# Square sums folded on VectorE, output rows gated by ScalarE, and a few waits moved, in a three-block transformer forward pass

**Trace summary.** How to read it: one execution, slowest core, us unless ns; L and a number is a source line. 1 busy time by engine, 2 the same in 40 slices (tenths; PEclk the granted TensorE clock), 3 DMA queues, 4 the chain that set the end, 5 groups by cost and what they waited for, 6 DMA issues and landing times. The chain is left out here.

```text
span 978.9 us, 19848 instructions
## 1 busy us (share of the span) xinstructions
PE 956.4 (98%) x7758; PEld 914.9 (93%) x7758; DVE 798.6 (82%) x1446; ACT 556.9 (57%) x1132; POOL 8.9 (1%) x24
## 2 busy tenths in 40 slices
PE   9989999999999999999999999999999999999997
PEld 6778779999999999978999999999998999999996
DVE  5768997898888777888799888877878968877776
ACT  3436875454444466575554444446667567776664
POOL 0101000000000000000000000000000000000000
PEclk9979999999999999999999999999999999999999
DMA  9976775798888756823489888876632546665631
GB/s 355 390 282 192 280 262 202 275 336 315 327 300 295 257 194 238 307 81 126 155 292 336 308 301 306 288 252 216 215 109 77 168 146 196 195 190 190 190 111 44
DMA packets 63228, 227.55 MB, mean 232 GB/s; under 512 B 7187, under 2 KB 7827, under 8 KB 63158
## 3 DMA queue, kind: packets, MB, share of 16 engines
q1 hardware_dynamic: 62102, 223.86, 65.5%
q0 software_dynamic: 768, 2.10, 0.8%
q10 hardware_dynamic: 288, 0.66, 0.2%
HBM read 225.01 MB, written 1.57 MB: 231 GB/s over the span
## 5 line engine op out<-in xcount | busy, mean ns | idle before, releaser
L2021 PE MATMUL bank<-hH,wH 128*128 128x258 f32 (+1 forms) x1520 | 438.2, 288 | 3.2 <-DVE hL L1364 1.6
L2022 PE MATMUL bank<-hL,wH 128*128 128x258 f32 (+1 forms) x1520 | 432.1, 284 | 0.0
L2023 PE MATMUL bank<-hH,wL 128*128 128x258 f32 (+1 forms) x1520 | 430.3, 283 | 0.0
L1317 DVE TENSOR_TENSOR wL<-raw,wH 128x1024 fp32r<-128x1024 f32 x264 | 320.9, 1221 | 16.6 <-ACT wH L797 14.9
L2021 PEld LDWEIGHTS bank<-hH,wH 128*128 128x128 f32 x1520 | 288.7, 190 | 9.9 <-issue 6.2
L2023 PEld LDWEIGHTS bank<-hH,wL 128*128 128x128 f32 x1520 | 290.0, 191 | 0.0
L2022 PEld LDWEIGHTS bank<-hL,wH 128*128 128x128 f32 x1520 | 289.5, 190 | 0.4
L797 ACT ACTIVATE wH<-raw 128x1024 fp32r<-128x1024 f32 x264 | 269.9, 1047 | 17.2 <-PE bank L2023 16.6
L2021 PE MATMUL bank<-aH,wH 128*128 128x256 f32 x592 | 168.2, 284 | 2.0 <-ACT pt L1038 1.8
L2023 PE MATMUL bank<-aH,wL 128*128 128x256 f32 x592 | 167.5, 283 | 0.0
L2022 PE MATMUL bank<-aL,wH 128*128 128x256 f32 x592 | 167.4, 283 | 0.0
(11 more groups left out here) (338 smaller groups left out, 1022.7 us busy)
## 6 DMA issues: line engine op xcount, KB each, us to landing
raw<-in_weights SPq DMA_DIRECT2D x264, 512.0 KB, 4.7
modbuf<-in_mods SPq DMA_DIRECT2D x129, 512.0 KB, 6.6
raw<-in_mods SPq DMA_DIRECT2D x10, 512.0 KB, 10.9
strips<-bias_table POOLq DMA_DIRECT2D x16, 128.0 KB, 6.2
strips<-in_mods SPq DMA_DIRECT2D x3, 512.0 KB, 15.0
modbuf<-in_weights SPq DMA_DIRECT2D x3, 512.0 KB, 14.2
x<-in_xT SPq DMA_DIRECT2D x2, 512.0 KB, 4.3
proj<-in_mods SPq DMA_DIRECT2D x2, 512.0 KB, 14.7
```

Source lines behind the costliest of these rows:

```text
L1317: V.tensor_tensor(wL[:, slot, :], raw[:, slot, :], wH[:, slot, :].bitcast(F32), ALU.subtract).then_inc(lo_ready[c], 1)
L2021: mm(out, lhs_h, rhs_h, start=start, stop=False, skip_group_check=True)
L2022: mm(out, lhs_h, rhs_l, start=False, stop=False, skip_group_check=True)
L2023: return mm(out, lhs_l, rhs_h, start=False, stop=stop, skip_group_check=True)
```

**Timings so far.**

- median of 3 runs: 978.06 us (977.02 to 979.84)
- the profiled execution: 980.7 us, its span 978.9 us
- TensorE matmuls busy: 956.4 us (98% of the span), 7758
- VectorE busy: 798.6 us (82%)
- ScalarE busy: 556.9 us (57%)
- granted TensorE clock, mean: 0.991
- granted clock in the passages at 155 to 172 and 672 to 689 us: 1.00
- granted clock from 30 to 60 us: 0.90

**Computes.**

```python
for layer in range(2):
    shift, scale, gate = split(c @ mod_w[layer, 0] + mod_b[layer, 0], 3)
    h = rms_norm(x, norm_w[layer, 0, 0]) * (1 + scale) + shift
    y = mixer_ab(h, ...) if layer == 0 else mixer_cd(h, ...)
    x = x + gate * rms_norm(y, norm_w[layer, 0, 1])
    shift, scale, gate = split(c @ mod_w[layer, 1] + mod_b[layer, 1], 3)
    h = rms_norm(x, norm_w[layer, 1, 0]) * (1 + scale) + shift
    g, u = split(h @ ffn_w_in[layer], 2);  y = (silu(g) * u) @ ffn_w_out[layer]
    x = x + gate * rms_norm(y, norm_w[layer, 1, 1])
# third block: x += gt1 * mixer(h1);  x += gt2 * conv_glu_ffn(h2);  out = rms_norm(x)
```

**Patch.** In passages B0/A1 to B3/A4 the input norm's squares are no longer summed by six matmuls inside and behind `first_pair`: VectorE adds them to one tile (`fold`), and one matmul (`folded_sum`) sums that tile, five eighths into the third weight unit. ScalarE multiplies the output rows by gate and norm weight (`weighted_row`), three rows ahead of the root, three behind it and two behind the first square; VectorE then scales and adds two rows at a time. The split of the fifth unit of a phase moves from ahead of the passage behind it. In `ab` one modulation job moves behind the copy of the gates, projection 15 is taken ahead of two exponentials, and the first output unit (unit 16) takes its column tiles in another order, with a wait for each bank. Three of the four `keep_clock` runs fall from 18 to 16 matmuls, ScalarE's function tables are loaded ahead of use, one bank of the FFN changes, and some jobs come later. Cut: the renaming of the semaphore `weighted_rows`, the job pacing in `cd` and `sb`, and the order of the turns in `sb`.

```diff
         PAIRS = [(NORMS.index(name), b) for name in NORMS
-                 for b in {"A1": (2, 3), "A2": (2, 3), "A3": (2, 3), "A4": (2, 3), "A6": ()}.get(name, range(4))]
+                 for b in {"A1": (3,), "A2": (3,), "A3": (3,), "A4": (3,), "A6": ()}.get(name, range(4))]
...
         def gu_banks(phase, t):
-            return (bank[0] if phase != "f2" and t == 0 else bank[4 + t % 2]), bank[7 - t % 2]
+            return (bank[0] if phase != "f2" and t == 0 else bank[4 + t % 2]), (bank[1] if t == 1 else bank[7 - t % 2])
...
-        TAIL_JOBS = {16: 2, 17: 2, 18: 1, 19: 1, 20: 1, 21: 1}
+        TAIL_JOBS = {0: 1, 16: 2, 17: 2, 18: 2, 19: 1, 20: 1, 21: 1}
+        SUM_STEP = 5
-            return 2 if t < 16 else TAIL_JOBS[t]
+            return TAIL_JOBS.get(t, 2)
...
                     raw_square(a, b)
+                    if b == 0:
+                        for k in range(6, KT):
+                            weighted_row(a - 1, k)
                 split_upto(base + RING)
                 norm_rstd(n)
+            def weighted_row(i, k):
+                if k == 0:
+                    wait_mods(act, i, GATE)
+                nc.scalar.activation(tt[:, k, :], bank[(2 if i in (0, 2) else 0) + k // 2][:, (k % 2) * S:(k % 2 + 1) * S],
+                                     ACT.Copy, scale=gw1[:, i, k:k + 1]).then_inc(weighted_rows, 1)
             def norm_b(i, phase):
...
                 squares(n, lambda b: wait_y(act, phase, b), lambda b: bank[Y_BANK.get(phase, 0) + b][:, :])
-                if phase in ("f0", "f1"):
-                    nc.scalar.preload_act_table_set("natural_log_exp_and_others")
+                for k in range(3):
+                    weighted_row(i, k)
                 norm_rstd(n)
+                for k in range(3, 6):
+                    weighted_row(i, k)
             def take_proj(phase, e, dst, scale=1.0, func=ACT.Copy):
...
                                      scale=scale).then_inc(ucol_ready, 1)
+                if phase == "sb" and e == 0:
+                    nc.scalar.preload_act_table_set("gelu_apprx_tanh_and_others")
                 split_upto(BASE[phase] + min(e + 6, NUNITS[phase] + 5 if phase == "cd" else 16))
...
                     last.then_inc(col_ready, 1)
+                    if t == 0:
+                        nc.scalar.preload_act_table_set("silu_and_others")
                     act.wait_ge(col_ready, at(g0 + t + 1, 2))
...
                                              bias=fcol[:, t % 2, 0:1]).then_inc(silu_ready, 1)
+                        if t == FT - 1:
+                            nc.scalar.preload_act_table_set("natural_log_exp_and_others")
                         split_high(nxt, i)
...
                     shift_high(a)
-                    split_upto(base + 3 * FT + 5)
                 if norm is not None:
...
                     ab_take_pt(2 * s - 2)
+                if s == 8:
+                    ab_take(15)
                 if s < 12:
...
                 for e in AB_FILL[s]:
-                    if e < 16:
+                    if e < 15:
                         ab_take(e)
...
                 V.tensor_tensor(buf[:, 0:S], buf[:, 0:S], buf[:, S:2 * S], ALU.add).then_inc(pair_ready, 1)
+            def fold(n):
+                dve.wait_ge(sq_ready, 4 * n + 2)
+                chain.inc(V.tensor_tensor(sq[:, 0, :], sq[:, 0, :], sq[:, 1, :], ALU.add))
+                dve.wait_ge(sq_ready, 4 * n + 4)
+                link(V.tensor_tensor(pr[:, 0, :], pr[:, 0, :], pr[:, 1, :], ALU.add))
+                link(V.tensor_tensor(sq[:, 0, :], sq[:, 0, :], pr[:, 0, :], ALU.add))
+                V.tensor_tensor(sq[:, 0, 0:S], sq[:, 0, 0:S], sq[:, 0, S:2 * S], ALU.add).then_inc(pair_ready, 1)
             def norm_b(i, m, a, base):
...
                     add_pair(n, b)
-                wait_mods(dve, m, GATE)
                 wait_mods(dve, a, SCALE)
...
                 def scaled(b):
-                    chain.inc(V.tensor_tensor(tt[:, 2 * b:2 * b + 2, :],
-                                              bank[(2 if i in (0, 2) else 0) + b][:, :].rearrange("p (k s) -> p k s", k=2),
-                                              bcast(rstd[:, :].unsqueeze(1), [P, 2, S]), ALU.mult))
+                    dve.wait_ge(weighted_rows, KT * m + 2 * b + 2)
+                    rows = tt[:, 2 * b:2 * b + 2, :]
+                    chain.inc(V.tensor_tensor(rows, rows, bcast(rstd[:, :].unsqueeze(1), [P, 2, S]), ALU.mult))
                     done.append(chain.n)
...
                     dve.wait_ge(chain.sem, done[b])
-                    for k in range(2 * b, 2 * b + 2):
-                        V.scalar_tensor_tensor(out=x[:, k, :], in0=tt[:, k, :], scalar=gw1[:, m, k:k + 1],
-                                               in1=x[:, k, :], op0=ALU.mult, op1=ALU.add).then_inc(x_ready, 1)
+                    rows = slice(2 * b, 2 * b + 2)
+                    V.tensor_tensor(x[:, rows, :], tt[:, rows, :], x[:, rows, :], ALU.add).then_inc(x_ready, 2)
                     if b < 3:
...
                     raw_low(a, 2 * b + 1)
-                for b in (2, 3):
-                    add_pair(NORMS.index(f"A{a}"), b)
+                fold(NORMS.index(f"A{a}"))
                 split_upto(base + RING)
...
             split_upto(8)
-            jobs_upto(JOBS_END["start"] + 2)
+            jobs_upto(JOBS_END["start"] + 1)
             take("gates")
...
             link(V.reciprocal(gt[:, :, :].rearrange("p q n -> p (q n)"), small[:, 0:48]))
+            jobs_upto(JOBS_END["start"] + 2)
             dve.wait_ge(con_landed, 16)
...
                     sum_square(NORMS.index(name), b)
-            def project(phase, e):
+            def folded_sum(a):
+                n = NORMS.index(f"A{a}")
+                pe.wait_ge(rstd_ready, n)
+                pe.wait_ge(pair_ready, PAIRS.index((n, 3)) + 1)
+                mm(bank[6][:, 0:S], ones, squares_buffer(n, 0)[:, 0:S], start=True, stop=True,
+                   skip_group_check=True).then_inc(sq_used, 4)
+            def project(phase, e, inner=lambda: None):
                 p = BASE[phase] + e
...
                 for k in range(KT):
+                    if e == 2 and k == SUM_STEP:
+                        folded_sum(2 if phase == "cd" else 4)
+                    if k == KT // 2:
+                        inner()
                     last = three(out, H3[:, k], L3[:, k], hH[:, k], hL[:, k], k == 0, k == KT - 1)
...
                             last.then_inc(unit_used[(p0 + e) % 3], 1)
-                    if a >= 1 and k in (3, 5):
+                    if a == 5 and k in (3, 5):
                         sum_square(n, (k - 3) // 2)
-                if a >= 1:
+                if a == 5:
                     sum_square(n, 2)
...
                         unit_ready(p, i)
-                        if t == 1 and n == 1:
-                            pe.wait_ge(rstd_ready, NORMS.index(f"A{a}") + 1)
                         slot = p % RING
...
                         for k in range(KT):
+                            if phase != "f2" and t == 1 and n == 0 and k == SUM_STEP:
+                                folded_sum(a)
                             last = three(bk[:, 0:HW], H3[:, k], L3[:, k], hH[:, k], hL[:, k], k == 0, k == KT - 1)
...
                     slot = p % RING
-                    for m in range(KT):
+                    for m in (0, 1, 4, 5, 6, 7, 2, 3) if t == 0 else range(KT):
+                        if t == 0 and m == 2:
+                            pe.wait_ge(gu_scaled, g0 + 2)
                         out = bank[m // 2][:, (m % 2) * S:(m % 2 + 1) * S]
...
                 pe.wait_ge(fT_ready, kt + 1)
-                if kt == 0:
-                    pe.wait_ge(pt_ready, 16)
-                    pe.wait_ge(proj_done, 13)
                 high, low = (aH[:, kt, :], aL[:, kt, :]) if kt < 4 else (hH[:, kt - 4, 0:S], hL[:, kt - 4, 0:S])
...
                 for m in tiles:
+                    if kt == 0 and m % 2 == 0:
+                        pe.wait_ge(*((pt_ready, 15), (pt_ready, 16), (proj_done, 13), (proj_done, 12))[m // 2])
                     last = three(bank[2 + m // 2][:, (m % 2) * S:(m % 2 + 1) * S], wH[:, slot, m * P:(m + 1) * P],
...
                         last.then_inc(y_ready, 1)
-                if m == KT - 1:
+                if KT - 1 in tiles if kt > 0 else 0 in tiles:
                     last.then_inc(unit_used[e % 3], 1)
+            def out_halves(e):
+                return ((6, 7, 4, 5), (2, 3, 0, 1)) if e == 16 else (range(KT // 2), range(KT // 2, KT))
             ab_project(6)
...
                 if 9 <= s <= 12:
-                    ab_out(AB_FILL[s][0], range(KT // 2))
+                    ab_out(AB_FILL[s][0], out_halves(AB_FILL[s][0])[0])
                     ab_turn(2 * s - 2)
...
                     else:
-                        ab_out(e, range(KT // 2 if n == 0 and s <= 12 else 0, KT))
+                        ab_out(e, out_halves(e)[1] if n == 0 and s <= 12 else range(KT))
```

(25 more changed lines are left out.)

**Outcome.** The kernel now needs 0.91% less time.

The changed kernel takes 970.83 us (967.78 to 971.72, median of 5) beside 978.95 us before: ratio 0.9909, 95% interval 0.9887 to 0.9932, so 8 to 9 us faster. The profiled execution took 970.83 us, its span 969.0 us.

A forecast was written before the change was run, and what follows sets the result against it. TensorE, 98% busy, was taken to bound the kernel. Passages 5.4 us, gates' wait 2.0 us and unit 16 0.9 us sum to 8.3 us: 978.1 - 8.3 = 969.8 us, range 966 to 974.5 us.

The forecast's parts named there:

- the passages: Four passages: removed projection stops and quicker VectorE, less the cost of folding, net about 1.35 us each, 5.4 us for four.
- The gates' wait: First mixer: TensorE's wait for the gates' copy, which stood behind a modulation job, nearly goes; 2.0 us gained.
- the wait of 2.6 us should nearly go: First mixer: TensorE's 2.6 us wait for the gates' copy nearly vanishes once the modulation job moves behind it.
- the job then delays the first scores: First mixer: the modulation job, moved later, delays the first scores a little; allowed for within the 2.0 us.
- The stops of the projection for the sums of squares: Each passage: three stops for the input norm's squares; the first gives little, the second 0.5 us, the last about 0.68 us.
- the second: Each passage: the projection's hold-up for the second pair of sums of squares loses 0.5 us, which the change recovers.
- the last four records: Each passage: the last four matmuls summing squares, behind the eighth row, cost about 0.68 us in full.
- the folded sum: Each passage: summing the folded tile on TensorE gives back 0.2 to 0.3 us of the gain.
- VectorE gets quicker behind the first pair of rows: Each passage: one 0.69 us addition replaces 0.88 us per pair; 0.6 us over three pairs, 0.4 us counted.
- Unit 16: First mixer: the 1.8 us wait ahead becomes work on other banks, but the next turn still waits; 0.9 us gained.
- The way to be slower: Every passage: VectorE falls behind, TensorE waits some 2 us, 8 us in all: about 978 us; chance of slower 0.05.

**Why the prediction was right in sum and wrong in its terms.**

The forecast was 969.8 us, measured were 970.83. That the sum held is luck, as two errors cancelled: the moved job was worth twice what was counted, the passages about two thirds.

**Main cause of the outcome: about half of the gain is one modulation job that no longer stands between the gates' projection and their copy.** The job takes 1.3 us, but VectorE stood 6.76 us for its matrix first, and the copy came 5.0 us later than TensorE's result allowed (53.78 instead of 48.8 us). Moved alone in the kernel before, it gave 975.12 us beside 979.4 us, ratio 0.9956 (0.9944 to 0.9969), 4.3 us. With everything else of the change and the job put back, the ratio was 0.9960 (0.9944 to 0.9976), 3.9 us.

**The gates' wait (2.0 us forecast, 4.3 measured).** The step that the wait of 2.6 us should nearly go was right. The step that the job then delays the first scores was not: with the job moved alone TensorE's wait for scores is 0.8 us, as before. In the whole change it is 2.2 us, but the added 1.4 us come some 50 us later, in part because VectorE stands 1.18 us for the matrix of another job. What the term left out is that the wait costs twice: TensorE stood idle for 2.6 us, and behind that its granted clock was 0.50 for 6.8 us in the profiled execution, 1.2 instead of 2.4 GHz, so that three matmuls took 0.64 us instead of 0.36. How long varies: with the job put back alone the wait is 3.0 us and 3.4 us at half clock follow. Filling the same wait with 12 matmuls without use, with no work moved, made the kernel 0.9976 (0.9960 to 0.9991) of its time, 2.3 us. The mean clocks over the runs of these two kernels, 0.9954 and 0.9929, say the same: 4.9 us less at half clock, half of which is lost work. The Trainium skill, "TensorE: Matmul & The Clock Gate", section "Terms", puts the penalty of throttled time at about that time multiplied by one minus the clock ratio; that gives an estimate of 2.4 us by these clocks beside 2.3 us measured, so it agrees here. The clock of 0.90 between 30 and 60 us stood in the table of the profile before and was not priced.

**The passages (5.4 us forecast, about 3.6 kept).** With the passages changed, but without the moved job and the edits at unit 16, the ratio was 0.9973 (0.9956 to 0.9991), 2.6 us. By the starts of the same matmuls in the profiled executions the four passages gain 4.5 us at their ends, 1.0 to 1.25 us each where 1.35 were forecast, and from the end of the first mixer to the end of the kernel 3.6 us are left. Of its terms:

- The stops of the projection for the sums of squares were right: the second gave 0.5 us, the last four records 0.67 us, the folded sum costs 0.27 us.
- That VectorE gets quicker behind the first pair of rows, of which 0.4 us a passage were counted, was the wrong step. The addition over 512 columns takes the 0.69 us that was assumed, beside 0.88 for two residual rows, and the cycle from pair to pair shrinks from 2.18 to 2.06 us. But both rows now come at its end; ScalarE's high part of the last pair starts later, and VectorE waits 0.58 us for it (0.18 before). From first to fourth pair it is 6.19 us beside 6.21. The term is zero. (The Trainium skill, "VectorE: DVE Perf Modes", section on the TRN2 errata, gives a float32 addition of two tensors as (N + 151) cycles at 0.96 GHz, 691 ns for 512; the trace's 0.69 us agrees.)
- Not foreseen: the last passage's gain is partly given back. TensorE leaves it 10.7 us ahead of the kernel before, but the norm's factor, which now waits for the fold and a sum five eighths into the third unit, is only 8.9 us ahead (680.42 us beside 689.35). In the third block every projection is scaled by it on VectorE and its bank is needed a few units later; TensorE waits 0.8 us and then in small pieces until its lead is 9.2 us. Putting back the pacing of the jobs there moved the wait by one unit and did not remove it: TensorE's lead fell to 9.7 us, which is the lead (9.74 us) of the first projection that ScalarE scales behind the factor. That the factor's delay is the cause is argued from these leads; no run shortened the fold alone. Nor did one take back the weight split that now stands behind the passage, and VectorE ends it at 680.92 us, just as the factor is there (680.84).

**Unit 16 (0.9 us forecast).** The step was that the wait of 1.8 us ahead of the first output unit becomes work on other banks, of which half comes back. By the traces of before and after the first half of the unit starts 1.4 us earlier, as its wait is gone, and the next two units give back 1.2 us: about 0.2 us. But in three of the five profiled kernels that keep the wait, 3.4 us at half clock follow it and 1.5 us are lost; not in the kernel before. The runs with and without it lie 1.3 us apart by ratio and 0.3 us the other way by median, so its worth is open.

**The way to be slower**, that VectorE falls behind with the fold and TensorE waits 2 us a passage, did not come about in the passages: the folded tile is there when TensorE comes to it, in all four. If the fold costs more than its matmul, it does so in the third block.

**What to carry to other kernels.**

Look at the granted clock behind every long wait of TensorE before pricing the wait: here 2.6 us of idleness cost about 4.3 us, and a dozen matmuls without use bought back half of it with nothing moved. Price an instruction that stands in the way with what it waits for itself: the job of 1.3 us held its engine 8 us, most of it for its matrix. When two instructions that feed another engine row by row are merged into one, the first row comes later; count the chain through the other engine as well as the shorter busy time. When TensorE gains in a stretch but a value that gates its consumers does not gain as much, the difference can come back as waits a few units later.

**What the runs showed of the hardware that was not expected.**

- The granted clock also fell where TensorE was shown 100% busy. In the changed kernel 128 records of small matmuls (64 x 64 weights, 15 columns) fill 56.4 to 60.2 us without a gap, at a clock of 1.00, and the stretch of 3.4 us at 0.51 begins right behind them. In six of the eight profiled kernels half clock begins amid these matmuls or within 1.1 us of their last; with 24 matmuls in the gates' wait, and with the passages alone, it does not.
- A plain float32 matmul of 128 columns takes 0.22 us and shows as two records 0.112 us apart (12 of them as 24 records in 2.84 us).
